# Layer 1's attention: queries and keys stored by residue, ALiBi as multiplied tables, edge pieces joined

### Which function is being tuned?

```python
SEQ = 2048; HEAD_DIM = 64; H_B = 16
DILATED_GROUPS = ((128, 1), (512, 4), (2048, 16))
...
def to_residue(t, dil):
    b, s, hh, dh = t.shape
    return t.reshape(b, s // dil, dil, hh, dh).transpose(0, 2, 1, 3, 4).reshape(b * dil, s // dil, hh, dh)
...
    qkv = (h @ w_qkv).reshape(b, s, N_GROUPS_B, 3, H_B, HEAD_DIM)
    for gi, (win, dil) in enumerate(DILATED_GROUPS):
        q = to_residue(qkv[:, :, gi, 0], dil)[:, :, :, None]
        k = to_residue(qkv[:, :, gi, 1], dil)
        v = to_residue(qkv[:, :, gi, 2], dil)
        # scores * dh**-0.5 - slope * dil * |s - t|, keys with |s - t| <= 64, softmax, times v
        o, lse = banded_attention(q, k, v, slopes, dil, win // (2 * dil), BLOCK_B)
        outs.append(from_residue(o[:, :, :, 0], b, dil))
        lses.append(from_residue(lse[:, :, :, 0], b, dil))
    wts = jax.nn.softmax(jnp.stack(lses), axis=0)
    o = jnp.einsum('gbsh,gbshd->bshd', wts, jnp.stack(outs).astype(jnp.float32))
    return o.astype(h.dtype).reshape(b, s, H_B * HEAD_DIM) @ w_out
```

### Which lines change?

Queries and keys are written residue by residue: the copies out of PSUM read with a stride of the dilation and write runs, and the scores' product reads both without a stride. ScalarE does the query copies (two of 64 rows for each block), VectorE those of the keys. The identity product goes; ScalarE builds a table exp(bias) for each head, and VectorE multiplies the exponentials by it, in each tile, between ScalarE's exponential and TensorE's product with V. The product with V takes each part's queries in one piece, and parts are joined into 40 tiles for each `j` (54 parts in them), so that an exponential covers a whole tile. The order of steps is flattened: one loop over all tiles of all items, in which the product with V lags by one tile more and the projections are spread evenly over an item's tiles. Ring order and scratch tables follow.

```diff
 def tiles1(g, B):
 
-    dil = GROUPS[g][1]
-    L = T // dil
+
+    L = T // GROUPS[g][1]
+    if g == 0:
+        lists = [[n for n in (4 * B - 1, 4 * B) if n >= 0], [4 * B + 1], [4 * B + 2], [n for n in (4 * B + 3, 4 * B + 4) if n < 16]]
+    elif g == 1:
+        lists = [[4 * B + m] for m in range(4)]
+    else:
+        lists = [[4 * B, 4 * B + 1], [4 * B + 2, 4 * B + 3]]
     out = []
-    for r in range(dil):
-        lo, hi = max(r * L, 512 * B) - r * L, min((r + 1) * L, 512 * B + 512) - r * L
-        for m in range(L // 128):
-            ulo, uhi = max(128 * m - 64, lo, 0), min(128 * m + 192, hi, L)
-            if uhi > ulo:
-                out.append((r, m, ulo, uhi))
+    for ns in lists:
+        tile, col = [], 0
+        for n in ns:
+            r = 128 * n // L
+            lo, hi = max(128 * n - 64, r * L, 512 * B), min(128 * n + 192, r * L + L, 512 * B + 512)
+            tile.append((n, lo, hi, col))
+            col += 2 * (hi - lo)
+        out.append(tile)
     return out
+
+
+def width1(tile):
+    n, lo, hi, col = tile[-1]
+    return col + 2 * (hi - lo)
+
+
+def part1(row, part):
+
+    n, lo, hi, col = part
+    return row[:, col:col + 2 * (hi - lo)].rearrange("p (h n) -> p h n", h=2)
...
-        for st in fill:
-            yield st
-        if g == 2:
-            fin = j
+        tiles = [(i, B, t) for B in range(4) for t in range(len(tiles1(g, B)))]
+        fill = project(i + 1) if i + 1 < len(ITEMS) else []
+        if g == 1 and j >= 2 and j % 2 == 0:
+            fill += outproj(j // 2 - 1)
+        share = spread(len(fill), len(tiles))
+        pre = finalize(j - 1) if g == 0 and j > 0 else []
+        for k, tile in enumerate(tiles):
+            flat.append((tile, pre[2 * k - 2:2 * k] if k > 0 else [], fill[slice(*share[k])]))
+    yield ("S1", si) + flat[0][0] + (0,)
+    for k in range(len(flat) + 1):
+        if k + 1 < len(flat):
+            yield ("S1", si) + flat[k + 1][0] + ((k + 1) % 2,)
+        if k < len(flat):
+            yield ("X1", si) + flat[k][0] + (k % 2,)
+            for st in chain(flat[k][1], flat[k][2]):
+                yield st
+        if k > 0:
+            i, B, t = flat[k - 1][0]
+            od = ((2, 3), (4, 5))[B % 2]
+            yield ("P1", si, i, B, t, od)
+            if t == len(tiles1(ITEMS[i][1], B)) - 1:
+                yield ("acc1", si, i, B, od)
...
+
+
+def residues(row, dil):
+
+    return row.rearrange("p (r s) -> p r s", r=dil)
+
+
+def by_residue(row, dil):
+
+    return row.rearrange("p (s r) -> p r s", r=dil)
...
+            if half == 1:
+                mm.then_inc(*PJ.up((kind, si, i, tb)))
+                release(n)
+                freed[b] = (S["act_q"] if kind == "q1" else S["dve_evac"], (kind, si, i, tb))
...
         elif kind == "S1":
             _, si, i, B, t, b = st
-            g = ITEMS[i][1]
-            dil = GROUPS[g][1]
-            r, m, ulo, uhi = tiles1(g, B)[t]
-            N = uhi - ulo
-            jlo = ulo - 128 * m + 64
-            k0, q0 = r + dil * 128 * m, r + dil * ulo
-            ps = PS[b][:, :].rearrange("p (h n) -> p h n", h=2)
             open_bank(b)
-            pe.wait_ge(S["dve_bias"], (si, i))
-            nc.tensor.matmul(ps[:, :, 0:N], P.ID[:, :], P.RDXY[:, i % 2, :, jlo:jlo + N], start=True, stop=False,
-                             skip_group_check=True)
             pe.wait_ge(S["pool_init"], (si, 1))
-            pe.wait_ge(S["dve_evac"], ("qk1", si, i))
-            nc.tensor.matmul(ps[:, :, 0:N], P.K1[:, i % 2, k0:k0 + dil * 127 + 1:dil],
-                             P.QXY[:, i % 2, :, q0:q0 + dil * (N - 1) + 1:dil], start=False, stop=True,
-                             skip_group_check=True).then_inc(*S["pe_s"].up((si, 1, i, B, t)))
-            S["pe_s"].points["item", si, i] = S["pe_s"].n
+            pe.wait_ge(S["act_q"], ("q1", si, i, 3))
+            pe.wait_ge(S["dve_evac"], ("k1", si, i, 3))
+            for k, part in enumerate(tiles1(ITEMS[i][1], B)[t]):
+                n, lo, hi, col = part
+                mm = nc.tensor.matmul(part1(PS[b], part), P.K1[:, i % 2, 128 * n:128 * n + 128], P.QXY[:, i % 2, :, lo:hi],
+                                      start=(k == 0), stop=True, skip_group_check=True)
+            mm.then_inc(*S["pe_s"].up((si, 1, i, B, t)))
             freed[b] = (S["act_p"], (si, 1, i, B, t))
...
-            b1 = uhi if L == 128 else 128 * m + 64
-            pieces = [(x, y) for x, y in ((ulo, min(uhi, b1)), (max(ulo, b1), uhi)) if y > x]
...
-            for x, y in pieces:
-                c0, fw = r * L + x - 512 * B, (r * L + x - 512 * B) not in seen
-                seen.add(c0)
-                nc.tensor.matmul(PS[od[0]][:, c0:c0 + y - x], P.V1[:, i % 2, n, 0:128], pt[:, 0, x - ulo:y - ulo], start=fw,
-                                 stop=True, skip_group_check=True)
-                mm = nc.tensor.matmul(PS[od[1]][:, c0:c0 + y - x], P.V1[:, i % 2, n, 64:192], pt[:, 1, x - ulo:y - ulo],
-                                      start=fw, stop=True, skip_group_check=True)
+            pe.wait_ge(S["dve_evac"], ("v1", si, i, 7))
+            pe.wait_ge(S["dve_p"], (si, 1, i, B, t))
+            for k, part in enumerate(tiles1(ITEMS[i][1], B)[t]):
+                n, lo, hi, col = part
+                for h in range(2):
+                    mm = nc.tensor.matmul(PS[od[h]][:, lo - 512 * B:hi - 512 * B], P.V1[:, i % 2, n, 64 * h:64 * h + 128],
+                                          part1(pt, part)[:, h], start=(t == 0 and k == 0), stop=True, skip_group_check=True)
...
-        elif kind == "P1":
-            _, si, i, B, t, b, od = st
-            r, m, ulo, uhi = tiles1(ITEMS[i][1], B)[t]
-            N = uhi - ulo
+        elif kind == "tab1":
+            _, si, i = st
+            j, g = ITEMS[i]
+            if i >= 2:
+                act.wait_ge(S["dve_p"], ("item", si, i - 2))
+            elif si > 0:
+                act.wait_ge(S["dve_p"], ("item", si - 1, 22 + i))
+            for h in range(2):
+                e1 = nc.scalar.activation(out=P.E1[:, i % 2, h, :], in_=P.D1[:, :], func=AF.Exp,
+                                          scale=GROUPS[g][1] * 2.0 ** (-(2 * j + h + 1) / 2.0))
+            e1.then_inc(*S["act_tab"].up((si, i)))
+        elif kind == "q1" and st[4] == 1:
+            _, si, i, tb, half, b = st
+            dil = GROUPS[ITEMS[i][1]][1]
+            act.wait_ge(S["pe_proj"], (kind, si, i, tb))
+            for h, rows in enumerate((slice(0, 64), slice(64, 128))):
+                q1 = nc.scalar.activation(out=residues(P.QXY[rows, i % 2, h, :], dil)[:, :, 512 // dil * tb:512 // dil * (tb + 1)],
+                                          in_=by_residue(PS[b][rows, :], dil), func=AF.Copy)
+            q1.then_inc(*S["act_q"].up((kind, si, i, tb)))
+        elif kind == "X1":
+            _, si, i, B, t, b = st
+            N = width1(tiles1(ITEMS[i][1], B)[t])
             q = npt % 4
             npt += 1
             act.wait_ge(S["pe_s"], (si, 1, i, B, t))
             if pt_free[q] is not None:
                 act.wait_ge(*pt_free[q])
-            nc.scalar.activation(out=P.PT[:, q, :].rearrange("p (h n) -> p h n", h=2)[:, :, 0:N],
-                                 in_=PS[b][:, :].rearrange("p (h n) -> p h n", h=2)[:, :, 0:N], func=AF.Exp,
+            nc.scalar.activation(out=P.PT[:, q, 0:N], in_=PS[b][:, 0:N], func=AF.Exp,
                                  scale=0.125).then_inc(*S["act_p"].up((si, 1, i, B, t)))
             pt_free[q] = (S["pe_pv"], (si, 1, i, B, t))
...
-        elif kind == "q1":
-            _, si, i, tb, b = st
+        elif kind == "k1" and st[4] == 1:
+            _, si, i, tb, half, b = st
+            dil = GROUPS[ITEMS[i][1]][1]
+            dve.wait_ge(S["pe_proj"], (kind, si, i, tb))
+            nc.vector.tensor_copy(out=residues(P.K1[:, i % 2, :], dil)[:, :, 512 // dil * tb:512 // dil * (tb + 1)],
+                                  in_=by_residue(PS[b][:, :], dil)).then_inc(*EV.up((kind, si, i, tb)))
...
-        elif kind == "k1":
-            _, si, i, tb, b = st
-            dve.wait_ge(S["pe_proj"], st)
-            nc.vector.tensor_copy(out=P.K1[:, i % 2, tsl(tb)], in_=PS[b][:, :]).then_inc(*EV.up(st))
...
+        elif kind == "X1":
+            _, si, i, B, t, b = st
+            dve.wait_ge(S["act_tab"], (si, i))
+            dve.wait_ge(S["act_p"], (si, 1, i, B, t))
+            for part in tiles1(ITEMS[i][1], B)[t]:
+                n, lo, hi, col = part
+                u = lo - (128 * n - 64)
+                pt = part1(P.PT[:, npt % 4, :], part)
+                mu = nc.vector.tensor_tensor(out=pt, in0=pt, in1=P.E1[:, i % 2, :, u:u + hi - lo], op=ALU.mult)
+            mu.then_inc(*S["dve_p"].up((si, 1, i, B, t)))
+            S["dve_p"].points["item", si, i] = S["dve_p"].n
```

More of the change, by code:

```diff
@@ L34, in ring_units @@
     for i, (j, g) in enumerate(ITEMS):
+        if i + 1 < len(ITEMS):
+            ring += [("qkvb", ITEMS[i + 1][0], ITEMS[i + 1][1], s) for s in range(3)]
```

(160 more changed lines are left out.)

5 lines of the change are left out of this document (removed).

### Where does the old version spend its time?

One profiled execution on the slowest core, in us unless ns is written; L12 is line 12 of the kernel. 1 busy time (PEld: TensorE's weight loads), 2 busy tenths in 40 slices (PEclk: granted clock), 3 DMA queues, 4 the chain that ended last, 5 costly groups with the idle time before them and its releaser, 6 DMA issues.

```text
span 4651.8 us, 70375 instructions; the slowest of 8 cores (4629.4 to 4651.8 us)
## 1 busy us (share of the span) xinstructions
PE 4243.6 (91%) x25248; PEld 2101.6 (45%) x25248; DVE 2203.0 (47%) x3395; ACT 1313.0 (28%) x2403; POOL 283.2 (6%) x494
## 2 busy tenths in 40 slices
PE   5788999999999997999967899999999999979998
PEld 2333444455555553444423334444545454534443
DVE  3654222555656566223356532326565656552234
ACT  3553011232222324100246530112322222241112
POOL 1000000100000000000010000001000000000000
PEclk9999999999999998999989999999999999979998
DMA  5012133111111112222330122130111111122211
GB/s 120 1 28 33 27 44 44 17 24 22 26 22 26 22 24 32 36 36 39 87 100 6 22 41 36 27 48 15 26 21 26 22 26 19 27 32 32 44 26 73
DMA packets 84972, 160.01 MB, mean 34 GB/s; under 512 B 8736, under 2 KB 8736, under 8 KB 84640
## 3 DMA queue, kind: packets, MB, share of 16 engines
q0 software_dynamic: 66816, 121.66, 18.0%
q1 hardware_dynamic: 17824, 33.84, 2.4%
HBM read 260.33 MB, written 16.78 MB: 60 GB/s over the span
## 4 chain that ended last, share of the span: by engine, by line
PE 82%; DVE 6%; ACT 5%; issue 5%; DMA 2%; ACTq 0%; DVEq 0%; POOL 0%; SPq 0%; POOLq 0%
PE ps L563 26%; PE ps L586 14%; PE ps L574 13%; PE ps L600 8%; PE ps L621 5%; PE ps L498 3%; PE ps L617 2%; PE ps L551 2%; PE ps L646 2%; PE ps L661 2%; DVE xT L819 2%; ACT PT L753 1%; PE ps L538 1%; PE ps L648 1%; PE ps L486 1%
## 5 line engine op out<-in xcount | busy, mean ns | idle before, releaser
L563 PE MATMUL ps<-A,RING 128*128 128x512 bf16 x5632 | 1242.9, 383 | 23.5 <-DVE A L831 16.6
L563 PEld LDWEIGHTS ps<-A,RING 128*128 128x128 bf16 x5632 | 554.0, 98 | 706.3 <-issue 55.2
L753 ACT ACTIVATE PT<-ps 128x512 bf16<-128x512 f32 (+3 forms) x864 | 400.9, 466 | 1284.1 <-PE ps L621 1269.8
L586 PE MATMUL ps<-A,RING 128*128 128x512 bf16 x3072 | 719.9, 388 | 39.6 <-DVE SCR L906 33.5
L884 DVE TENSOR_TENSOR SCR<-ps,PT 128x512 bf16<-128x512 f32 x352 | 243.3, 691 | 971.2 <-PE ps L563 971.2
L819 DVE TENSOR_TENSOR xT<-ps,xT 128x512 f32<-128x512 f32 x704 | 471.0, 688 | 392.8 <-PE ps L574 309.6
L574 PE MATMUL ps<-SCR 128*128 128x512 bf16 x2816 | 632.2, 384 | 0.0
L742 ACT ACTIVATE PT<-ps 128x512 bf16<-128x512 f32 x352 | 210.2, 597 | 1388.2 <-PE ps L563 1388.1
L586 PEld LDWEIGHTS ps<-A,RING 128*128 128x128 bf16 x3072 | 303.3, 100 | 429.6 <-issue 116.1
L574 PEld LDWEIGHTS ps<-SCR 128*128 128x128 bf16 x2816 | 278.0, 99 | 340.3 <-issue 34.5
L600 PEld LDWEIGHTS ps<-RING,A 128*128 128x128 bf16 x6144 | 394.0, 120 | 68.7 <-issue 48.5
(11 more groups left out here) (76 smaller groups left out, 3136.7 us busy)
## 6 DMA issues: line engine op xcount, KB each, us to landing
RING<-wts POOLq DMA_DIRECT2D x360, 256.0 KB, 4.3
SCR<-wts POOLq DMA_DIRECT2D x104, 256.0 KB, 8.8
xT<-xin SPq DMA_DIRECT2D x8, 2048.0 KB, 18.9
yout<-SCR SPq DMA_DIRECT2D x64, 256.0 KB, 2.5
SCR<-sink SPq DMA_DIRECT2D x1, 256.0 KB, 3.0
GAINS<-gains SPq DMA_DIRECT2D x1, 20.0 KB, 1.9
```

The costliest lines, as they stand in the source:

```text
L563: mm = nc.tensor.matmul(PS[b][:, :], P.slot_proj(n, kc), P.A[:, kc, tsl(tb)], start=(kc == 0), stop=(kc == 7))
L586: mm = nc.tensor.matmul(PS[b][:, :], P.slot_proj(n, kc), P.A[:, kc, tsl(tb)], start=(kc == 0), stop=(kc == 7))
L753: nc.scalar.activation(out=P.PT[:, q, :].rearrange("p (h n) -> p h n", h=2)[:, :, 0:N], in_=PS[b][:, :].rearrange("p (h n) -> p h n", h=2) ...
```

### What were the times without the change?

| | before |
|---|---|
| time, median of 3 (lowest to highest) | 4701.6 us (4645.08 to 5001.12) |
| time of the profiled execution, its span | 4652.81 us, 4651.8 us |
| TensorE busy, granted clock of the 8 cores | 4243.6 us (91%), 0.964 to 0.971 |
| VectorE busy | 2203.0 us (47%) |
| ScalarE busy | 1313.0 us (28%) |
| chain that ended last, by engine | PE 82%, DVE 6%, ACT 5%, issue 5%, DMA 2% |
| same chain, lines of layer 1's attention | L586 14%, L600 8%, L621 5%, L617 2%, L646 2%, L648 1% |

### Did it help?

New time over old: 0.9443, so faster.

The change made the kernel faster. Undisturbed executions took 4381.23 and 4387.2 us, against 4640.65 to 4652.81 us before: ratio 0.9443, 95% interval [0.9402, 0.9484].

The account below looks back on a forecast made before the run. TensorE was taken to bound layer 1's attention: a gross 285 us saved, less 20 to 50 us of new waits, left about 245 us net from 4652, so 4405 us, range 4320 to 4520.

Parts of the forecast that it names:

- new waits: Layer 1's attention, VectorE over 85% busy where accumulation meets the output projection: 20 to 50 us of the gain given back.
- the identity product: Layer 1's attention, both sequences: dropping 307,200 streamed columns, at 0.22 us per 512, saves TensorE about 130 us.
- the joins: Tiles of layer 1's attention: joining pieces saves perhaps 10 to 15 us more.
- The stride: Scores in layer 1's attention, dilations 4 and 16: unstrided reads save about 9 us per pair of heads, 145 us for 16.
- VectorE and ScalarE: Busy time in one sequence's layer 1 attention: VectorE near 590 us, ScalarE about 410 us and not limiting.
- The other side: All 864 multiplications exposed between exponential and product with V: 363 us outweigh the gain, about 4730 us; slower had chance 0.02.

### Why was the prediction right, and where it was off?

The prediction said: 4405 us, in a range of 4320 to 4520, because TensorE bounds layer 1's attention and would lose about 285 us of work, of which new waits would give back 20 to 50. Undisturbed executions took 4381 and 4387 us. The direction, the place and the mechanism held; some terms were mis-sized, and that the sum came within 24 us is partly luck: the identity product counted for too much, the joins for too little. A stage is, in what follows, layer 1's attention of one sequence; each core runs two.

**The main cause is TensorE's stream in layer 1's attention.** Its busy time in the two stages fell by 293 us (893.2 to 745.4 in the first, 891.3 to 745.7 in the second), the stages became 263 us shorter, and the rest of the span by about 8 us. The largest single part is the stride of the queries. With queries and keys laid out in the order of time again, all else as changed, the kernel took 4518 to 4523 us, 137 us more; with the queries alone, 4525 to 4527 us.

**The stride: predicted 145 us, measured 137.** The prediction took one product of the kernel before as a ruler for another: the identity product streamed the same columns into the same bank without a stride, in 0.22 us for 512, where the scores took 0.46 at dilation 4, and 0.46 for 256 columns at dilation 16. After the change a dilation-16 tile of 512 columns takes 0.22 us. The ruler was a good one: it stood in the same tile and the same chain. The estimate lumped keys and queries together, though. The runs show that the strided keys, which are loaded as weights, cost the path nothing: with keys by residue and queries strided the kernel is as slow as with both strided.

The Trainium skill, "SBUF — State Buffer", section "Door 1: The DMA port swizzle", says that SBUF has cachelines of 16 bytes, that two hits in a line are enough for full bandwidth, and that bf16 can be strided by up to 8 elements for free. By that, dilation 4 would have cost nothing and only dilation 16 would gain. The trace does not agree for the streamed operand of a matmul: at dilation 4, with two elements in 16 bytes, a streamed column took twice the unstrided time (0.46 against 0.22 us for 512), and at dilation 16 four times (0.46 against 0.11 for 256).

**The identity product: predicted 130 us of TensorE's work, part of which VectorE's multiplications would give back; the swap was worth 79 us net.** With the identity product put back and the multiplications gone, the kernel took 4457 to 4469 us. TensorE's extra busy time in that run is 60 us in the first stage and 57 in the second, 117 us in all, somewhat under the term as predicted. But 17 and 16 us of it come back as idle time in the changed kernel. So of the work that left the engine about two thirds (79 of 117 us) came off the kernel's time. A kernel with neither the identity product nor the multiplications shows the two apart: the product alone made the stages 54 and 52 us longer, 106 us where 130 were forecast, and the multiplications alone 11 us longer each.

**The joins: predicted 10 to 15 us, measured 65.** This is the step that was clearly mis-sized. I counted only matmuls, and joining leaves their columns as they are. With one part in each tile again the kernel took 4446 to 4452 us. In its trace 58 of the 65 us lie in the two stages. Two short parts share one exponential and one PSUM bank, so the scores find their bank free more often (26.2 instead of 39.3 us of waiting in a stage), and the multiplications hold the product with V for less (7.7 instead of 13.3 us). Against that, the projections waited longer for key copies (15.7 instead of 6.8 us). In the first stage TensorE's idle time was 14 us lower with the joins, and its busy time, on the same columns, 13 us lower at a granted clock of 0.97 instead of 0.95. By this rough split (some matmuls have no record) about half of the gain is less waiting and half is the same work done faster; why the clock was higher stays open.

**The new waits: predicted 20 to 50 us, where accumulation meets the output projection.** The size was right: TensorE's idle time grew by 15 us in each stage, 30 in all. The place was only partly so, and the size is in part luck. VectorE did get as full there as forecast (over 85%): during the first output projection it was busy for 27.4 of 29.8 us, 92%. But waiting of the output projection for VectorE grew only from 23.0 to 28.6 us in a stage, where it had been expected to make up most. The larger item is a trade that the prediction did not have: before, the product with V waited 25.8 us for exponentials, in 72 waits of at most 0.7 us; now the scores wait 26.2 us for the exponential that frees their bank, in 18 waits of up to 3.1. Of these, 21.7 us lie ahead of 128-column parts, which open tiles only in items of dilation 1. In ScalarE's list of steps that exponential comes after finishing steps of the pair of heads before, which wait for VectorE's accumulation. The chain of the changed kernel shows it, piece by piece (start, us, what; pieces under 0.2 us left out):

```profile
1177.12 1.08 DVE SCR L931
1178.33 0.63 ACT RSTD L763
1178.97 0.64 ACT RSTD L764
1179.99 0.24 issue
1180.23 0.57 ACT SCR L743
1180.82 0.59 ACT SCR L743
1181.43 0.61 ACT PT L754
1182.17 0.38 PE ps L616 x2
```

An accumulation (L931) releases the logarithms (L763, L764); query copies (L743) and only then the exponential (L754) follow, and the scores (L616) go last: 5 us of chain with no matmul in it, in which TensorE stood idle for 3.0. The multiplications are not the reason: without them the scores still waited 24.1 us for exponentials, and the kernel became only about 15 us faster.

**VectorE and ScalarE: predicted about 590 and 410 us busy in a stage, measured 553 and 385.** The 432 multiplications kept VectorE busy for 137 us, not 150 to 170. A 512-wide one took 427 ns, close to the 420 of layer 0, but neighbours overlap: the two 256-wide ones of one tile took 0.46 to 0.51 us together, and 299 ns each on the mean. On ScalarE the forecast left out that joining saves exponentials: 320 in a stage, 176 us, where 432 took 201.

**The other side: predicted 4730 us if every multiplication stood exposed.** Of 864 multiplications the product with V waited for ten, 15 us in all, in agreement with the 15 to 22 us that leaving them out saved.

**The ledger nearly closes.** Stride and identity product both put back give 4584 to 4589 us, 202 us over the changed kernel; taken singly they give 137 + 79 = 216, so they overlap by 14. From there to the kernel before are 60 us. If the joins are worth as much there as the 65 us that they are worth in the changed kernel, they cover it, and the flattened loop, the query copies on ScalarE and the product with V in one piece, at which the prediction set nothing of its own, come to about zero together. That is a subtraction and not a measurement: none of these three was run alone, and in the chain of a stage the product with V alone fell from 67 to 56 us.

### What carries over to other kernels?

Look for a matmul whose streamed operand has a stride, compare its piece in the chain with an unstrided one of the same width, and let the copy that leaves PSUM anyway do the reordering: here that moved the stride to where it cost nothing (690 ns for a copy with or without it). When work leaves the engine that bounds a stage, count what the others must now do between two of its steps as well, and what stands ahead of them in the same engine's list of steps. Joining tiles can be worth more than its matmuls say, since each tile pays for an exponential, a bank and a hand-over: here 65 us with the same matmul columns.

### What did the hardware show that I had not expected?

- Reading PSUM with a stride of 4 or 16 float32 in a copy cost nothing: VectorE's key copy took 691 ns on the mean (a third of the copies have dilation 1) and 689 ns in the kernel with the layout put back, ScalarE's 64-row query copy 590 ns in both.
- A stride cost the streamed operand of a matmul twice the time at 4 bf16 elements (0.46 against 0.22 us for 512 columns) and four times at 16 (0.92 against 0.22); the same strides on the weights raised the median load from 98 to 112 ns and did not show in the kernel's time (4518 to 4523 us with them, 4525 to 4527 without).
- Neighbouring instructions of VectorE overlapped: the two 256-wide multiplications of one tile took 0.46 to 0.51 us together, and 299 ns each.
